# A hybrid decoder step in split fp32: VectorE's order in the mixers, gates by tanh, branch 2's prompt columns normalised early, splits made with the merge

## The edit

- GLA: DVE takes the first output of the ml panels ahead of the subtractions g_v, which become two instead of four; the take behind the mLSTM's rows goes, and the clears of m_qwz and m_qz stand behind the last takes.
- mLSTM: the ones products of a branch use two pairs of banks in turn, the first two without a piece ahead; the copies of the columns m_cols stand ahead of a take; m_kw is made in two operations instead of five; a take moves behind the first state copy; four pieces of PE instead of two precede the wait for ml_wi.
- Attention's start: the norm of branch 1 ahead of the values' transposes on PE and of their copies on ACT; four pieces behind the first scores; the first two gates behind the first exponentials.
- `queries_apart` is done by POOL, between the weights of merge 0 and merge 1; branch 1's low parts are made in turns 3 and 5.
- The gates are tanh(z/2); the takes of branch products multiply by (u + 1), and the split of MG by 0.5.
- Branch 2's prompt columns (512 of 544) are normalised directly after the sixteenth value copy, the sample columns at the end.
- Six of eight splits of MG are made between the last merge outputs. The copies of the embedding's projection stand between the adds of the down product.

```diff
@@ branch_pe @@
 for hd in range(HEADS):
-    fill(1)
+    if hd >= 2:
+        fill(1)
     pe.wait_ge(s.bn_sq, b * HEADS + hd + 1)
-    if hd or b:
-        pe.wait_ge(s.bn_ln, b * HEADS + hd)
+    if hd >= 2 or b:
+        pe.wait_ge(s.bn_ln, b * HEADS + max(hd - 1, 0))
     for half in range(2):
-        mm = pe.matmul(M[:, half, 0:HALF], ones[:, :], rO[b][:, hd, half * HALF:(half + 1) * HALF],
@@ branch2_scaled @@
+dve.wait_ge(s.bn_r, 4 + q + 1)
+dve.scalar_tensor_tensor(out=oraw[2][:, ALL[q], cols], in0=oraw[2][:, ALL[q], cols], scalar=ghead[:, 2:3],
+                         in1=rO[2][:, ALL[q], cols], op0=ALU.mult, op1=ALU.mult).then_inc(s.bn_o, 1)
@@ queries_apart, gpsimd @@
+def queries_apart(pool):
+    pool.wait_ge(s.rope_done, 8)
+    pool.wait_ge(s.ml_sd, PT + 1)
+    pool.memset(d_qbd[:, :, :, :, :], 0.0).then_inc(s.qbd_ready, 1)
...
+            pool.tensor_copy(flat[:, :, q0:q0 + DEC_SEQ],
+                             C[lo64[m], hd, SEQ:T].rearrange("p (b t) -> p b t", b=DEC_BATCH)
+                             ).then_inc(s.qbd_ready, 1)
+    pool.wait_ge(s.qbd_ready, 1 + 2 * HEADS)
...
-    for name in ("ml", "df", "merge0", "merge1", "merge2"):
+    for name in ("ml", "df", "merge0"):
+        both_loop(pool, name)
+    queries_apart(pool)
+    for name in ("merge1", "merge2"):
         both_loop(pool, name)
@@ gla_dve @@
-for m in range(2):
-    dve.wait_ge(s.g_b_ready, m + 1)
...
-        step(dve.tensor_tensor(g_v[:, m, lo:hi].rearrange("p (n t) -> p n t", n=n),
-                               cum[:, :, width - 1:width].to_broadcast([P, n, width]), cum, ALU.subtract))
+taken()
...
+for lo, hi, n, width in ((0, SEQ, NCH, CH), (SEQ, T, DEC_BATCH, DEC_SEQ)):
...
+    step(dve.tensor_tensor(g_v[:, :, lo:hi].rearrange("p m (n t) -> p m n t", n=n),
+                           cum[:, :, :, width - 1:width].to_broadcast([P, 2, n, width]), cum, ALU.subtract))
...
-taken()
...
+taken.rest()
...
-taken.rest()
@@ mlstm_dve @@
+for bank, j0, j1 in ((0, 0, 2), (1, 2, 3)):
...
+    step(dve.tensor_copy(m_cols[0:NS, j0:j1, PT, :], cols[0:NS, :, PT, :]))
...
 taken()
-dve.wait_ge(s.ml_col_ps, 1)
-for bank, k0, k1 in ((0, 0, 8), (1, 8, 12)):
-    step(dve.tensor_copy(m_cols[:, 0:PT, k0:k1],
...
-for i, n in enumerate(TILES):
-    step(dve.scalar_tensor_tensor(out=m_kw[0:n, i, :, :], in0=m_kT[0:n, i, :, :], scalar=DK ** -0.5,
...
+    step(dve.scalar_tensor_tensor(out=m_kw[0:n, i0:i1, :, :], in0=m_kT[0:n, i0:i1, :, :], scalar=DK ** -0.5,
+                                  in1=m_cols[0:n, 1, i0:i1, :].unsqueeze(3).to_broadcast([n, i1 - i0, HEADS, DK]),
...
-taken()
 dve.wait_ge(s.mst_in, 48)
...
     dve.wait_ge(s.ml_c, i + 1)
+    if i == 0:
+        taken()
@@ mlstm_pe @@
     mm.then_inc(s.ml_wi_ps, 1)
-fill(2)
+fill(4)
@@ attention_act @@
-to_tokens_act(act, TOK["dv"], lambda i, n: dv[0:n, i, :, :], HEADS * DV, HEADS)
...
 branch_squares(act, 1)
 branch_factors(act, 1)
-gates(2)
+to_tokens_act(act, TOK["dv"], lambda i, n: dv[0:n, i, :, :], HEADS * DV, HEADS)
 def keys_out(i):
...
         exps(n)
+    if n == 0:
+        gates(2)
     if n:
...
+act.wait_ge(s.pv_copied, PT * HEADS)
+for hd in range(HEADS):
+    act.activation(rO[2][:, hd, 0:SEQ], oraw[2][:, hd, 0:SEQ], ACT.Square).then_inc(s.bn_sq, 1)
+for hd in range(HEADS):
+    act.wait_ge(s.bn_ps, 2 * HEADS + hd + 1)
+    act.activation(rO[2][:, hd, 0:SEQ], M[:, hd, :], ACT.Ln, scale=1.0 / DV,
+                   bias=epsc[:, 0:1]).then_inc(s.bn_ln, 1)
...
+    act.wait_ge(s.bn_ln, 2 * HEADS + 2 * (q + 1))
+    act.activation(rO[2][:, pair, 0:SEQ], rO[2][:, pair, 0:SEQ], ACT.Exp, scale=-0.5).then_inc(s.bn_r, 1)
 for g in range(2):
...
+            branch2_high(act, (n - 3) // 2, slice(0, SEQ))
         act.wait_ge(s.tok_ps, TOK["page"] + n + 1)
...
-branch_factors(act, 2)
-for q in range(2):
-    branch_high(act, 2, q)
...
+branch2_high(act, 2, slice(SEQ, T))
@@ attention_dve @@
-        elif n == 2:
-            queries_apart()
-        elif n < 5:
-            branch_low(dve, step, 1, n - 3)
+        elif n in (3, 5):
+            branch_low(dve, step, 1, (n - 3) // 2)
         outputs()
 for g in range(2):
-    outputs(3 + g)
+    if g == 0:
+        for q in range(2):
+            branch2_scaled(dve, q, slice(0, SEQ))
+    outputs(4)
...
+    branch2_low(dve, step, g, slice(0, SEQ))
     outputs(2)
...
 outputs(2 * 16 - outputs.n)
+branch2_scaled(dve, 2, slice(SEQ, T))
 outputs()
-for q in range(2):
-    branch_scaled(dve, 2, q)
+branch2_low(dve, step, 2, slice(SEQ, T))
 outputs()
-for q in range(2):
-    branch_low(dve, step, 2, q)
@@ attention_pe @@
+fill(2)
+branch_pe(pe, 1, fill)
 fill(1)
+pe.wait_ge(s.bn_ln, 8)
 pe.wait_ge(s.out_taken, OUT["df"] + 12)
 to_tokens_pe(pe, TOK["dv"], [dvf[:, m, :] for m in range(4)], fill)
-fill(2)
-branch_pe(pe, 1, fill)
-fill(2)
-pe.wait_ge(s.bn_ln, 8)
-pe.wait_ge(s.tok_copied, TOK["dv"] + 5)
 pe.wait_ge(s.rope_done, 8)
...
         scores(n)
+    if n == 0:
+        fill(4)
+        pe.wait_ge(s.tok_copied, TOK["dv"] + 5)
...
-pe.wait_ge(s.qbd_ready, 1)
+pe.wait_ge(s.qbd_ready, 1 + 2 * HEADS)
 pe.wait_ge(s.e_ready, 2 * PT * HEADS)
 pe.wait_ge(s.pv_copied, PT * HEADS)
+for hd in range(HEADS):
+    pe.wait_ge(s.bn_sq, 2 * HEADS + hd + 1)
+    pe.matmul(M[:, hd, :], ones[:, :], rO[2][:, hd, 0:SEQ], start=True, stop=True).then_inc(s.bn_ps, 1)
+fill(2)
+pe.wait_ge(s.bn_ln, 3 * HEADS)
...
 fill(2 * 48 - fill.n)
-branch_pe(pe, 2, fill)
+pe.wait_ge(s.bn_sq, 3 * HEADS + 1)
...
+fill(4)
@@ gate_sigmoid, merge_output @@
-act.activation(u_g[:, m % 2, :], u_g[:, m % 2, :], ACT.Sigmoid).then_inc(s.u_sig, 1)
+act.activation(u_g[:, m % 2, :], u_g[:, m % 2, :], ACT.Tanh, scale=0.5).then_inc(s.u_sig, 1)
...
-    step(dve.tensor_tensor(halves(u), out2(out % 2), halves(u), ALU.mult))
+    step(dve.scalar_tensor_tensor(out=halves(u), in0=halves(u), scalar=1.0, in1=out2(out % 2),
+                                  op0=ALU.add, op1=ALU.mult))
     dve.sem_inc(s.out_taken, 1)
@@ merged_low @@
+def merged_low(dve, m):
...
+    dve.wait_ge(s.mh_ready, m + 1)
+    dve.scalar_tensor_tensor(out=mL[:, m, :], in0=MG[:, m, :], scalar=0.5, in1=mH[:, m, :].bitcast(F32),
+                             op0=ALU.mult, op1=ALU.subtract).then_inc(s.ml_split, 1)
@@ add_to_h @@
         x_low(dve, n, m - 1, gain)
+    if m == KD - 1:
+        last()
     if m > 1:
         add_square(dve, n, m - 1, sq)
+last()
 x_low(dve, n, KD - 1, gain)
+last()
@@ proj_output @@
-def proj_dve(dve):
...
+def proj_output(dve, m):
+    dve.wait_ge(s.proj_done, m + 1)
+    dve.tensor_copy(halves(e_p[:, m, :]), out2((OUT["ple"] + m) % 2)).then_inc(s.proj_taken, 1)
+    dve.wait_ge(s.proj_taken, m + 1)
+    dve.sem_inc(s.out_taken, 1)
@@ scalar, vector @@
-gates.rest()
+for q in range(1, 4):
+    gates(2)
+    for m in (2 * q - 2, 2 * q - 1):
+        merged_high(act, m)
...
-merged_act(act)
+for m in (6, 7):
+    merged_high(act, m)
+act.wait_ge(s.ml_split, KD)
+act.dma_start(h[:, :, :], spill).then_inc(s.h_back, 16)
...
-outputs.rest()
-merged_dve(dve)
+outputs(36 - outputs.n)
+for q in range(1, 4):
+    outputs(4)
+    for m in (2 * q - 2, 2 * q - 1):
+        merged_low(dve, m)
+for m in (6, 7):
+    merged_low(dve, m)
...
-add_to_h(dve, 2, "down", s.h_ffn, gains[:, 2, :], sq2, 4)
-proj_dve(dve)
+proj_taken = Between(lambda m: proj_output(dve, m), KD)
+add_to_h(dve, 2, "down", s.h_ffn, gains[:, 2, :], sq2, 4, proj_taken)
+proj_taken.rest()
```

More of the change, by code:

```diff
@@ L652, in branch_factors @@
                 act.wait_ge(s.bn_ps, b * HEADS + hd + 1)
-                act.activation(halves(rO[b][:, hd, :]), M01, ACT.Ln, scale=1.0 / DV,
+                act.activation(halves(rO[b][:, hd, :]), (M01, M23)[hd % 2], ACT.Ln, scale=1.0 / DV,
                                bias=epsc[:, 0:1]).then_inc(s.bn_ln, 1)
@@ L1512, in attention_act @@
                     act.wait_ge(s.sp_copied, 2)
[L1513 to L1516 removed]
+                    act.activation(rO[2][:, :, SEQ:T], oraw[2][:, :, SEQ:T], ACT.Square).then_inc(s.bn_sq, 1)
+                    act.wait_ge(s.bn_ps, 3 * HEADS + 1)
+                    act.activation(rO[2][:, :, SEQ:T], M[:, 0, 0:HEADS * NS].rearrange("p (h t) -> p h t", h=HEADS), ACT.Ln,
+                                   scale=1.0 / DV, bias=epsc[:, 0:1]).then_inc(s.bn_ln, 1)
+                    act.wait_ge(s.bn_ln, 3 * HEADS + 1)
+                    act.activation(rO[2][:, :, SEQ:T], rO[2][:, :, SEQ:T], ACT.Exp, scale=-0.5).then_inc(s.bn_r, 1)
+                    branch2_high(act, 2, slice(SEQ, T))
                 def attention_dve(dve, step, outputs):
```

85 lines of the change are left out of this document (45 added, 40 removed).

## The computation

```python
xn = rmsnorm(h, g_mix)
gq, gk, gv, gr, glr, mq, mk, mv, mo, mif, dq, dk, dv = split(xn @ w_in)
o_a = rmsnorm(gla(gq, gk, gv, log_sigmoid(glr @ w_gk + b) / 16)) * silu(gr)
o_m = sigmoid(mo) * rmsnorm(mlstm(mq, mk, mv, gates(mif)))
o_d = rmsnorm(diff_attention(rope(dq), rope(dk), dv)) * (1 - lam_init)
g = sigmoid(xn @ w_gate)                          # three gates of 1024 channels
merged = g0 * (o_a @ w_a) + g1 * (o_m @ w_m) + g2 * (o_d @ w_d)
h = h + merged @ w_out
h = h + (silu(xf @ w_ffn_gate) * (xf @ w_ffn_up)) @ w_ffn_down     # xf = rmsnorm(h)
h = h + sigmoid(rmsnorm(h) @ w_ple_gate) * (p @ w_ple_proj)
```

## Where the time went without the edit

| | us |
|---|---|
| median of 3 runs | 2559.25 (2553.18 to 2563.7) |
| the profiled execution, its own time | 2556.49 |
| its span | 2554.7 |
| PE busy | 2359.1 |
| DVE, ACT, POOL busy | 1067.4, 690.3, 1051.9 |
| mean granted TensorE clock | 0.955 of full |

### One profiled run, no edit

The page is one execution under the profiler, slowest core; times in us unless marked ns, Lnnn a source line. Parts: engine busy times, 40 slices in busy tenths (PEclk is TensorE's granted clock), DMA queues, the critical chain, the costliest instruction groups (busy, mean ns, idle before and its releaser), DMA issues. The chain is left out here.

```text
span 2554.7 us, 43509 instructions
## 1 busy us (share of the span) xinstructions
PE 2359.1 (92%) x17974; PEld 2263.6 (89%) x17974; DVE 1067.4 (42%) x1289; ACT 690.3 (27%) x1006; POOL 1051.9 (41%) x472
## 2 busy tenths in 40 slices
PE   4989898989999999999969998978999999999996
PEld 3978797878899999999968988977898999999995
DVE  3173653641335443312534537356224444342236
ACT  3130313322214222222232131233222332222222
POOL 3444344432454444344344443434336444444431
PEclk9999899998999999999989999989899999999998
DMA  3522315223332332223135141331332323232221
GB/s 99 143 58 61 75 50 107 63 76 91 92 116 85 91 88 84 77 87 100 34 95 130 51 97 40 53 113 55 100 113 70 114 87 90 83 88 77 89 85 43
DMA packets 370870, 213.87 MB, mean 84 GB/s; under 512 B 34290, under 2 KB 356950, under 8 KB 370210
## 3 DMA queue, kind: packets, MB, share of 16 engines
q1 hardware_dynamic: 369186, 205.11, 29.3%
q10 hardware_dynamic: 1536, 6.69, 0.7%
HBM read 195.88 MB, written 15.88 MB: 83 GB/s over the span
## 5 line engine op out<-in xcount | busy, mean ns | idle before, releaser
L536 PE MATMUL G<-xH,wH 128*128 128x272 f32 x3616 | 789.6, 300 | 76.0 <-DVE xL L596 43.0
L536 PE MATMUL G<-xH,wL 128*128 128x272 f32 x3616 | 761.9, 293 | 0.0
L536 PE MATMUL G<-xL,wH 128*128 128x272 f32 x3616 | 760.9, 293 | 0.0
L536 PEld LDWEIGHTS G<-xH,wH 128*128 128x128 f32 x3616 | 581.2, 193 | 106.7 <-issue 54.2
L528 POOL TENSOR_TENSOR wL<-raw,wH 128x1024 fp32r<-128x1024 f32 (+2 forms) x186 | 421.3, 2265 | 599.1 <-ACT wH L1851 290.4
L536 PEld LDWEIGHTS G<-xL,wH 128*128 128x128 f32 x3616 | 583.3, 193 | 0.0
L536 PEld LDWEIGHTS G<-xH,wL 128*128 128x128 f32 x3616 | 579.4, 194 | 0.0
L481 POOL TENSOR_TENSOR wH<-raw,ones 128x1024 fp32r<-128x1024 f32 x120 | 234.3, 1953 | 698.0 <-PE G L536 691.9
L484 POOL TENSOR_TENSOR wL<-raw,wH 128x1024 fp32r<-128x1024 f32 x120 | 301.7, 2514 | 9.4
L465 ACT ACTIVATE wH<-raw 128x1024 fp32r<-128x1024 f32 (+2 forms) x116 | 105.5, 911 | 375.6 <-PE G L536 344.4
L1851 ACT ACTIVATE wH<-raw 128x1024 fp32r<-128x1024 f32 x82 | 87.0, 1061 | 325.8 <-PE G L536 325.8
(11 more groups left out here) (345 smaller groups left out, 3043.3 us busy)
## 6 DMA issues: line engine op xcount, KB each, us to landing
raw<-in_w_in SPq DMA_DIRECT2D x72, 512.0 KB, 3.8
raw<-in_w_gate SPq DMA_DIRECT2D x48, 512.0 KB, 3.8
raw<-in_w_ffn_gate SPq DMA_DIRECT2D x44, 512.0 KB, 3.8
raw<-in_w_ffn_up SPq DMA_DIRECT2D x44, 512.0 KB, 3.8
raw<-in_w_branch SPq DMA_DIRECT2D x24, 512.0 KB, 3.5
raw<-in_w_ffn_down SPq DMA_DIRECT2D x32, 384.0 KB, 3.3
raw<-in_w_ffn_down SPq DMA_DIRECT2D x32, 320.0 KB, 3.1
d_kr<-in_cache_k SPq DMA_DIRECT2D x32, 256.0 KB, 2.9
```

The source lines that it names most:

```text
L536: mm = pe.matmul(G[:, slot, half, 0:HALF], w[n % SPLIT][:, wk, :], x[:, xk, half * HALF:(half + 1) * HALF], start=(start and at == 0 and w ...
```

## Expected

TensorE, busy 92% of the span, was taken as the bound: only its idle time, slow clock and matmuls count. Ten terms summed to 60.4 us off 2556.5, giving 2496.1, or about 2499 on the median's scale; range 2466 to 2534.

## Timing with the edit

The kernel now needs 2.7% less time.

The changed kernel took 2487.43 us (median of 4 runs, 2483.52 to 2493.89) against 2557.78 us before (4 runs, 2553.18 to 2563.7): a ratio of 0.9725, 95% interval 0.9697 to 0.9753. The profiled execution took 2491.14 us, its span is 2489.4. The forecast was 2499, with a range of 2466 to 2534.

A forecast was written before the change was run, and what follows sets the result against it.

The forecast's parts named there:

- Parts 1 to 3: GLA's start, value transposes and mLSTM: earlier takes and reordered work shorten PE's waits; gains of 10, 6.5 and 9 us.
- DVE frees other banks in turn later; I take 7.5 of 12.0: GLA's start: of PE's 12.0 us wait on B, 7.5 was counted as gained, both layers together.
- Part 4: Attention's start: gates without table loads, behind the first exponentials, and more pieces remove PE's idle time; gain 14.5 us.
- Part 5: Sixteen attention turns: queries spread by POOL and low parts in later turns make DVE's takes less late; gain 17 us.
- part 10: Merge outputs: small new waits for tanh gates, spread takes and low parts between turns; cost 8 us, both layers.
- Rival C: Attention turns: DVE stays late, as POOL's work remains and may stretch its operations; 2514 to 2546 us, chance 0.21.
- Part 6: Behind the last value product: branch 2's early norm stalls PE, 12.0 us a layer before clock; cost 28.6 us in all.
- the 9 to 10 that the prediction named as a sign: Merge output after branch 2's early norm: a new PE wait on DVE, twice, longest 9 to 10 us.
- Part 7: End of branch 2: PE's 10.7 us wait, the slow clock behind it and most ones products go; gain 21 us.
- Part 8: Output projection: early splits remove a 9.3 us wait, less 2.7 for the residual's return; gain 8 us, both layers.
- Part 9: Down product to per-layer embedding: copies between the adds remove a 6.8 us wait and slow clock; gain 11 us.
- its sign that PE's busy time falls little beyond the clock's part: Whole kernel: PE's busy time was to fall by only a few microseconds beyond what the clock gives.

## Afterwards

### Why the prediction was right, and where it was not

The direction and the size were right: 2487.43 lies in the range, 11.6 below the forecast. The make-up of the sum was not. The prediction's clock terms (2.5, 1.5, 3, −5, 5.2, 1.4 and 5.4 in parts 1, 2, 4, 6, 7, 8 and 9) add up to 14.0, and the other 46.4 of its 60.4 are waits and ones products. In the profiled executions idle time fell by 27.0 and busy time by 38.3. Waits were forecast too well by some 19 us and the clock too low by some 24; that the two cancel, and 65.3 stands beside 60.4, is partly luck.

*Parts 1 to 3.* The sum to m_wi was right (9.9 a layer) but not as told. The wait on B shrank from 12.0 to 2.1, more than was taken; in exchange PE waits 5.5 a layer for the keys. The step "DVE frees other banks in turn later; I take 7.5 of 12.0" had the loss in the wrong place: it is a chain behind the take. DVE comes to the keys 3.0 us later (158.99 for 155.96), since three operations ahead of them are stretched by 2.1, 0.9 and 2.0. POOL's passes over a weight chunk run at just these times, and in the kernel before they don't. This agrees with what the prediction took from the Trainium skill, "SBUF — State Buffer", section "Terms".

*Part 4.* The 10.4 and the 3.2 went. The stretch gained 12.1 for 10.1, and its clock rose from 0.90 to 0.96. (Ahead of the first exponential the kernel before does two gates, not the four that part 4 names; the two table loads are there.)

*Parts 5 and 10.* 11.2 a layer for 4.5: this is the largest mis-sized term. PE's waits on takes inside the turns fell from 14.6 to 7.2 in the first layer. Part 5 had taken 8.5 off them and part 10 put 4 back, 4.5 net; the waits gave 7.4 net. The rest, 3.6 a layer, is busy time, with the clock up from 0.94 to 0.97; neither part had a term for it. Rival C, stretched operations that leave DVE late, did not happen: POOL's added copies cost the turns nothing that shows, and with the copies back on DVE the take rows were 1.5 higher.

*Part 6.* Right to 0.3 us in the chain. The new row is 7.2 long, not the 9 to 10 that the prediction named as a sign: the ones products took 3.67, and the 1.14 ahead of them has a row of its own. Where the clock holds, taking the wait away gives 14.1 for both layers, half of 28.6; the other half is not lost to the wait on output 18: the chain still waits for the squares (2.3), and the ones products lie there instead of at the end, which the sum had as a cost in part 6 and as a gain in part 7.

*Part 7.* The row of 10.7 went as said. What failed is that nothing else was taken to be late there. The prediction counted DVE and ACT at the end of branch 2 but not SP's queue: two pieces more were done ahead, and the load of the next weights, behind the wait for the sample columns, became the bound (12.2, shown by the kernel with the loads ahead).

*Part 8.* Sized +8, measured about 1. The waits of 9.3 and 0.7 became 3.6 and 5.1: DVE's wait for the residual's DMA is 8.78 before and 9.13 after; the DMA is still issued behind the last split, and PE reaches the third product before the first output can be taken. The prediction named this and took 2.7 for it; it is 5.1, and mL's row, said to vanish, kept 3.6.

*Part 9.* Right: 5.4 a layer for 5.5, and 9.1 alone.

*What no part had.* The first group of value products ran at 0.55 before and at 1.00 after, 9.5 us less in each layer, while the second went from 1.00 to 0.79, 3.2 the other way. That is 12.6 us of the 38.3. It comes with branch 2's early norm: with that norm late and everything else as changed, the first groups are at 0.55 and the second at 1.00 again, in both layers. It also goes with the stall in it. With output 18 taken first and one piece between pages, eight groups of eight ran at 0.79 or less; with the stall there, the first group ran at 1.00 in seven layers of eight (all but the second layer of the kernel with the queries on DVE). So the stall that part 6 priced as pure loss gave back part of its cost as clock, and hid the loss of part 7. The prediction let slow clock lie only behind waits, so its sign that PE's busy time falls little beyond the clock's part holds by the letter alone; why a stall ahead of a group keeps its clock up stays open.

The best version found is the change with the take of output 18 first, branch 2's loads ahead and the pieces spread: 2447.47 us, and with the keys first 2447.96, which can't be told apart. Against the change's 2487.43 both are 1.6% faster.
